# Rotary partner rows of the second block: copies inside SBUF in place of a permutation product

## The chip, the cores and the metric

One core of a Trainium2 chip runs two transformer blocks, each of two layers, in one launch. The metric is the device time of one execution in microseconds (us), the median of the runs of a kernel. Lower is better.

## The reference

The second block takes the hidden state `x` of 256 tokens x 1024 features. In each of its layers a normed `x` is multiplied by one wide matrix, and the columns are split: pool input, three convolution inputs, queries, keys and values of 12 heads of 64 features, and gates. The change touches what is done to queries and keys:

```python
ROT_DIM = HEAD_DIM // 4          # 16 of 64 features of a head are rotated

def apply_partial_rope(u, cos, sin):
    half = ROT_DIM // 2
    uf = u[..., :ROT_DIM].astype(jnp.float32)
    u1, u2 = uf[..., :half], uf[..., half:]
    rot = jnp.concatenate([u1 * cos - u2 * sin, u2 * cos + u1 * sin], axis=-1).astype(u.dtype)
    return jnp.concatenate([rot, u[..., ROT_DIM:]], axis=-1)
...
h = rmsnorm(x, norm_mix_pre[l])
a_in, b_x, b_b, b_c, q, k, v, gate_in = split_cols(h @ w_in[l], IN_SPLITS)
...
q = apply_partial_rope(q.reshape(b, s, ATTN_HEADS, HEAD_DIM), cos, sin)
k = apply_partial_rope(k.reshape(b, s, ATTN_HEADS, HEAD_DIM), cos, sin)
```

Each of the first 8 features of a head has a partner 8 features on. The rotated value is the feature times cosine plus its partner times sine, with a minus sign for the first 8. The other 48 features stay.

## The kernel before

Everything lies with features on the 128 partitions and the 256 tokens along the free axis. One tile of queries or keys holds two heads (partitions 0 to 63 and 64 to 127), so the rows that are rotated are partitions 0 to 15 and 64 to 79.

**The weights** stream from HBM in chunks of 128 x 1536 numbers (768 KB), in the order in which they are used. The SyncE queue (SP) issues all loads in order, into a ring of five raw buffers (`RAW = 5`, line 2592). The load of chunk c waits until chunk c - 5 is free. ScalarE copies a chunk into `weights_hi` in reduced precision (line 645), VectorE writes the rest `weights_lo = raw - weights_hi` (line 656) and so frees the raw buffer. GpSimd does this for chunks 0 and 1 of each layer (line 669). The halves have rings of four (`SPLIT = 4`), and a chunk is split about two chunks ahead of the products that use it.

**A job** is a product of the stream with an operand. TensorE does three matmuls for each block of 128 rows (low x high, high x low, high x high: lines 791, 793, 794 where features come out on partitions, 800, 802, 803 for values). Results go into a rotation of three PSUM banks. A chunk holds 12 blocks of 128 x 128.

**The order** is a list written out by hand, `order_b`. All engines walk through the same list, each doing its own part of an entry and waiting on semaphores for the others. The part around the change is

```python
order_b += [("job", "q0"), ("adds", "n1"), ("job", "k0"), ("mean", "n1"), ("job", "q1"), ("factor", "n1"), ("turn", "q0"), ("job", "k1"), ("turn", "k0"),
            ("mem_squares", 0), ("job", "q2"), ("turn", "q1"), ("job", "k2"), ("turn", "k1"), ("mem_mean", 0), ("job", "v0"), ("mem_factor", 0), ("turn", "q2"), ("job", "v1"), ("turn", "k2"),
            ("job", "a0"), ("job", "a1"), ("pool", 0), ...
```

Jobs `q0` to `k2` are six projections of 256 columns (16 blocks each). Job `q0` takes chunks 0 and 1, and `k0`, `q1`, `k1`, `q2`, `k2` end in chunks 3, 4, 5, 7 and 8. `v0` (512 columns of values) ends in chunk 11, `v1` in chunk 12, and `a0` begins there; `a0` and `a1` have blocks of 96 columns. ScalarE copies a projection from PSUM into `QKB` (mark `qk_raw`, line 2303). `factor n1` gives the cosine and sine rows `COSR` and `SINR`, scaled by the norm.

**A turn** is the rotation of one projection, two jobs after it. TensorE multiplies `QKB` by `turn_dil`, a 128 x 128 matrix of 0, 1 and -1 which puts the partner with its sign into each rotated row, and 0 into the others (line 2133, an ordinary f32 product with 512 columns). VectorE multiplies `QKB` by `COSR` (line 2495), the product by `SINR` into `T2` (line 2496), and adds (line 2500, mark `qk_rope`). There are six turns in each of the two layers. The first scores of the attention wait for the last, `k2`, well behind `v1`.

`T1` and `T2` are two tiles of 128 x 512 which also hold the hidden values of the feed-forward parts and the merge of the three branches.

Of the kernel before, what the change touches and what calls it, by code (L numbers as in the profile page):

```python
# [11 lines left out]
ALU = mybir.AluOpType  # L12
# [3 lines left out]
P = 128  # L16
# [3 lines left out]
DEPTH = 2  # L20
# [41 lines left out]
RAW = 5  # L62
# [9 lines left out]
    return np.cos(ang.astype(np.float64)).astype(np.float32), np.sin(ang.astype(np.float64)).astype(np.float32)  # L72


def turn(pairs):

    m = np.zeros((P, P), np.float32)
    for a, b in pairs:
        m[b, a] = -1.0
        m[a, b] = 1.0  # L80
    return m


def constants():

    cols = {}

    def put(name, a):
        full = np.zeros((P, a.shape[1]), np.float32)
        full[: a.shape[0]] = a  # L90
        cols[name] = full

    pos = np.arange(T)
    put("ident", np.eye(P, dtype=np.float32))
    put("ones", np.ones((P, P), np.float32))
    inv = np.zeros((P, 1), np.float32)
    freq = (np.float32(500000.0) ** (-np.arange(0, ROT, 2, dtype=np.float32) / np.float32(ROT))).astype(np.float32)
    for h in range(2):
        for i in range(ROT // 2):
            inv[h * DHD + i] = inv[h * DHD + ROT // 2 + i] = freq[i]  # L100
    put("inv_freq", inv)

    def tables(name, parts, size):

        c, s = np.ones((T, size), np.float32), np.zeros((T, size), np.float32)
        for r, dim, p in parts:
            co, si = rope_table(p, dim, 10000.0)
            h = dim // 2
            c[:, r:r + h] = c[:, r + h:r + dim] = co.T
            s[:, r:r + h], s[:, r + h:r + dim] = -si.T, si.T  # L110
        for what, a in (("cos_", c), ("sin_", s)):
            put(what + name, a.reshape(QT, P, size).transpose(1, 0, 2).reshape(P, QT * size))

    tables("dif", [(0, DIF_D, pos)], DIF_D)
    tables("gqa", [(0, GQA_D // 2, pos // GRID_W), (GQA_D // 2, GQA_D // 2, pos % GRID_W)], GQA_D)
    tables("mla", [(0, ROPE, pos)], ROPE)

    put("turn_dil", turn([(h * DHD + i, h * DHD + ROT // 2 + i) for h in range(2) for i in range(ROT // 2)]))

    mask = np.full((P, NG, QT, P), NEG, np.float32)  # L120
    t = P + np.arange(P)[:, None]
    for g, (window, dil) in enumerate(DILS):
        back = t - np.arange(T)[None, :]
        ok = (back >= 0) & (back % dil == 0) & (back <= (window // dil) * dil)
        mask[:, g] = np.where(ok, 0.0, NEG).reshape(P, QT, P)
    put("mask", mask.reshape(P, NG * T))
    cnt = np.stack([1.0 / np.minimum(np.arange(16) + 1, w).astype(np.float32) for w in POOLS]).astype(np.float32)
    put("inv_count", np.broadcast_to(cnt.reshape(1, -1), (P, NP_ * 16)))
    at, n = {}, 0
    for k, a in cols.items():  # L130
        at[k] = (n, n + a.shape[1])
        n += a.shape[1]
    return at, np.ascontiguousarray(np.concatenate(list(cols.values()), 1))
# [275 lines left out]
def transformer(nc, known, stream_a, jobs_a, stream_b, jobs_b, const_at,  # L409
                x_in, mem_in, pos_in, w_a, w_b, gains_a, gains_b, consts, out):  # L410
    ctx = ExitStack()
    with ctx:
# [71 lines left out]
            return CM[:, a:b]  # L484

        ident, ones = const("ident"), const("ones")
        KB = (const_at["turn_dil"][0], consts.shape[1])
        CB = place("const_b", KB[1] - KB[0])

        def const_b(name):  # L490
# [6 lines left out]


        a1 = Area(arena)
        KA = (const_at["cos_dif"][0], const_at["turn_dil"][0])  # L500
        CA = a1.place("const_a", KA[1] - KA[0])

        def const_a(name):
# [76 lines left out]
                  for n, part in enumerate(("hi", "lo"))]  # L580
# [8 lines left out]
        ring = bank + score_bank + [out_bank]  # L589
        ring_free = {}  # L590

        arrived = {0: [ctx.enter_context(nc.semaphore(f"a_arrived{i}")) for i in range(RAW)],
                   1: [ctx.enter_context(nc.semaphore(f"b_arrived{i}")) for i in range(RAW)]}
        loaded = {n: ctx.enter_context(nc.semaphore(f"loaded_{n}"))
                  for n in ("x", "x_rest", "mem", "pos", "const", "const_a", "const_b", "gains_a", "gains_b", "rope_gains", "out", "out_rest")}
        per_slot = [[len(range(i, s.chunks, RAW)) for i in range(RAW)] for s in (stream_a, stream_b)]

        def arrival(b, l, c):
            return arrived[b][c % RAW], l * (16 * per_slot[b][c % RAW]) + 16 * (c // RAW + 1)


        class Plan:
# [1050 lines left out]
        def vector_a(dve, l):  # L1653
# [4 lines left out]
            for kind, name in order_a:  # L1658
# [76 lines left out]
                    nc.vector.tensor_copy(ROW[:, 48:50], pl.bank("lam_sum")[:, 0:2]).then_inc(*s.mark("lam_prod", 1))  # L1735
                elif kind == "tables":
                    vector_tables(dve, l)
                elif kind == "rope":
                    vector_rope(pl, dve, l, name)
                elif kind == "roots" and name in ("early", "late"):  # L1740
# [107 lines left out]
        for kind, name in order_b:  # L1848
# [4 lines left out]
            elif kind == "job" and name == "mv":  # L1853
                uses_b += [("mv", ("values_first", "mv")), ("mv_rest", ("values", "mv"))]
            elif kind == "job" and name not in WIDE:
                uses_b.append((name, free_b(name)))
            elif kind == "turn":
                uses_b.append((f"{name}_turn", ("qk_t2", name)))
        plan_b = Plan(1, B, stream_b, jobs_b, uses_b, {
            "x": (XH, XL, lambda k: ("norm_lo", ("n1", k))), "x2": (XH, XL, lambda k: ("norm_lo", ("n2", k))),  # L1860
            "x3": (XH, XL, lambda k: ("norm_lo", ("n3", k))), "mem": (MNH, MNL, lambda k: ("mem_lo", k)),
# [3 lines left out]
            "h": (HH2, HL2, lambda k: ("hidden_lo", k))}, ("ua", "ub", "ma", "mb", "mc"))  # L1865
        plan_b.of_pool = {0, 1}


        D_STEPS = [(h, m) for h in range(DH) for m in range(QT)]

# [240 lines left out]
        def tensor_b(pe, l):  # L2111
# [4 lines left out]
            for kind, name in order_b:  # L2116
# [9 lines left out]
                    first_products(pl, pe, l, name, first_of_b[name])  # L2126
                elif kind == "job":
                    products(pl, pe, l, name)
                elif kind == "turn":
                    at = qk_at(name)  # L2130
                    pe.wait_ge(*s.at(l, "qk_raw", name))
                    ps = start_use(pl, pe, l, f"{name}_turn")
                    nc.tensor.matmul(ps[:, :], const_b("turn_dil"), QKB[:, at:at + 2, :].rearrange("p a n -> p (a n)"),
                                     start=True, stop=True).then_inc(*s.mark("filled", f"{name}_turn"))
                elif kind == "dilated":
                    a, b, c = dil_phase(name)
                    if a is not None:
# [252 lines left out]
        def vector_b(dve, l):  # L2390
# [4 lines left out]
            for kind, name in order_b:  # L2395
# [32 lines left out]
                    vector_hidden2(dve, l, name)  # L2428
                elif kind == "ffn_lo":
                    vector_hidden2_lo(dve, l, name)  # L2430
                elif kind == "spread":
                    vector_post(pl, dve, l, name)
                elif kind == "mem_mean" and l == 0:
# [54 lines left out]
                            dve.wait_ge(*s.at(l, "merge_part" if b == 1 else "merged", i))  # L2488

                elif kind == "turn":  # L2490
                    at = qk_at(name)
                    q = QKB[:, at:at + 2, :]
                    dve.wait_ge(*s.own(l))
                    dve.wait_ge(*s.at(l, "filled", f"{name}_turn"))
                    nc.vector.tensor_tensor(q, q, twice(COSR), ALU.mult).then_inc(*s.mark("qk_t1", name))
                    nc.vector.tensor_tensor(two(T2[:, :]), two(pl.bank(f"{name}_turn")[:, :]), twice(SINR), ALU.mult)\
                      .then_inc(*s.mark("qk_t2", name))
                    dve.wait_ge(*s.at(l, "qk_t1", name))
                    dve.wait_ge(*s.at(l, "qk_t2", name))
                    nc.vector.tensor_tensor(q, q, two(T2[:, :]), ALU.add).then_inc(*s.mark("qk_rope", name))  # L2500
                elif kind == "pool":
                    vector_pool(dve, l, name)
                elif kind == "conv":
# [70 lines left out]

        @block.sync
        def _(sp):
            sp.dma_start(GA[:, :, :], gains_a[:, :, 0:na]).then_inc(loaded["gains_a"], 16)
            for b, pl, s, stream, src in ((0, plan_a, A, stream_a, w_a), (1, plan_b, B, stream_b, w_b)):
                if b == 1:
# [4 lines left out]
                for l in range(DEPTH):  # L2584
                    for c in range(stream.chunks):
# [3 lines left out]
                        else:  # L2589
                            sp.wait_ge(*s.at(l, *pl.raw_mark(c - RAW)))  # L2590
                        n = stream.used[c]
                        sp.dma_start(raw[c % RAW][:, 0:n], src[l, c, :, 0:n])\
                          .then_inc(arrived[b][c % RAW], 16)
                        if (b, l, c) == (0, 0, 0):
                            sp.dma_start(X[:, 0:KD // 2, :], x_in[:, 0:KD // 2, :]).then_inc(loaded["x"], 16)
                            sp.dma_start(X[:, KD // 2:, :], x_in[:, KD // 2:, :]).then_inc(loaded["x_rest"], 16)
# [153 lines left out]
```

## Time and profile before

| What | Value |
|---|---|
| Median of the runs | 1689.45 us |
| Runs | 1692.49, 1687.24, 1689.45 us |
| Profiled execution: span from the first to the last instruction | 1685.7 us |
| Profiled execution: its own time | not listed apart from its span |
| Median less the span | 3.75 us |
| TensorE matmul busy | 1646.5 us (98%) |
| VectorE busy | 1204.1 us (71%) |
| ScalarE busy | 900.1 us (53%) |
| GpSimd busy | 114.5 us (7%) |

The second block runs from about 697 us on. Its first projections with their turns lie at 699 to 759 us in layer 0 and at 1190 to 1250 us in layer 1. Busy times of TensorE are those of overlapping matmuls whose ends are modelled, so starts are a better measure of its pace.

### The profile page before, as it was taken

The page shows a single profiled execution, that of the slowest core. Times are in us where ns is not written, and L with a number is a line of the kernel's source. Part 1 is how long each engine was busy: PE and PEld are TensorE (multiplying, and loading weights), DVE is VectorE, ACT ScalarE, POOL GpSimd, SP SyncE. Part 2 cuts the span into 40 slices and gives each one's busy share as a digit, 9 for nine tenths or more (in the row PEclk, how much of TensorE's full clock was granted, in tenths as well). Part 3 has the DMA queues.
Part 4 walks back from the last instruction along what each step waited for, and adds up shares of the span by engine and source line. Part 5 has one row for each costly group of instructions (what it writes and reads, how often), then busy time and mean ns, then how long its engine had stood idle before and what let it go on. Part 6 is the DMA issues. An engine that isn't in the chain of part 4 may idle for free.

```text
span 1685.7 us, 31906 instructions
## 1 busy us (share of the span) xinstructions
PE 1646.5 (98%) x13590; PEld 1584.5 (94%) x13590; DVE 1204.1 (71%) x1781; ACT 900.1 (53%) x1378; POOL 114.5 (7%) x72
## 2 busy tenths in 40 slices
PE   9988999999899999999999999999999999999997
PEld 9977999999789999989999989999899999899997
DVE  5887777557967776476858768983667768669963
ACT  5575644455775444544545765544435546656542
POOL 2010000020110000210000110001100001010000
PEclk9999999999999999999999999999999999999999
DMA  8323555553225555545345335554445445345650
GB/s 289 98 74 99 202 192 196 177 192 130 92 92 191 198 191 190 217 167 200 113 134 190 135 131 191 203 186 170 156 162 169 136 165 188 119 148 191 209 188 36
DMA packets 52830, 274.31 MB, mean 163 GB/s; under 512 B 6096, under 2 KB 6736, under 8 KB 52560
## 3 DMA queue, kind: packets, MB, share of 16 engines
q1 hardware_dynamic: 52544, 271.22, 46.9%
q8 instruction: 107, 1.75, 0.4%
q10 hardware_dynamic: 144, 1.05, 0.2%
q14 instruction: 35, 0.29, 0.1%
HBM read 271.19 MB, written 1.05 MB: 162 GB/s over the span
## 4 chain that ended last, share of the span: by engine, by line
PE 77%; DVE 15%; ACT 4%; issue 2%; DMA 1%; SPq 0%; ACTq 0%; DVEq 0%
PE bank L791 16%; PE bank L794 16%; PE bank L793 16%; DVE weights_lo L656 3%; PE scores L791 3%; PE scores L794 3%; PE scores L793 3%; PE heads L791 2%; PE heads L794 2%; PE heads L793 2%; DVE x_lo L938 1%; PE scores L1895 1%; ACT weights_hi L645 1%; ACT probs L1209 1%; PE heads L1923 1%
## 5 line engine op out<-in xcount | busy, mean ns | idle before, releaser
L656 DVE TENSOR_TENSOR weights_lo<-raw,weights_hi 128x1536 fp32r<-128x1536 f32 (+2 forms) x344 | 584.0, 1716 | 222.1 <-ACT weights_hi L645 221.7
L645 ACT ACTIVATE weights_hi<-raw 128x1536 fp32r<-128x1536 f32 (+4 forms) x352 | 499.8, 1440 | 171.4 <-PE bank L794 76.4
L791 PE MATMUL bank<-x_hi,weights_lo 128*128 128x256 f32 (+1 forms) x1588 | 445.7, 281 | 1.6 <-DVE weights_lo L656 1.6
L793 PE MATMUL bank<-x_lo,weights_hi 128*128 128x256 f32 (+1 forms) x1588 | 439.4, 277 | 0.0
L794 PE MATMUL bank<-x_hi,weights_hi 128*128 128x256 f32 (+1 forms) x1588 | 439.3, 277 | 0.0
L791 PEld LDWEIGHTS bank<-x_hi,weights_lo 128*128 128x128 f32 (+1 forms) x1588 | 296.6, 187 | 7.3 <-issue 4.3
L793 PEld LDWEIGHTS bank<-x_lo,weights_hi 128*128 128x128 f32 (+1 forms) x1588 | 296.9, 187 | 2.0 <-issue 2.0
L794 PEld LDWEIGHTS bank<-x_hi,weights_hi 128*128 128x128 f32 (+1 forms) x1588 | 296.5, 187 | 0.0
L791 PE MATMUL bank<-hidden_hi,weights_lo 128*128 128x256 f32 x692 | 191.5, 277 | 0.7 <-DVE hidden_lo L2240 0.7
L793 PE MATMUL bank<-hidden_lo,weights_hi 128*128 128x256 f32 x692 | 191.0, 276 | 0.0
L794 PE MATMUL bank<-hidden_hi,weights_hi 128*128 128x256 f32 x692 | 191.0, 276 | 0.0
L791 PEld LDWEIGHTS bank<-hidden_hi,weights_lo 128*128 128x128 f32 x692 | 129.9, 188 | 1.2 <-DVE hidden_lo L2240 1.1
L793 PEld LDWEIGHTS bank<-hidden_lo,weights_hi 128*128 128x128 f32 x692 | 129.9, 188 | 0.0
L794 PEld LDWEIGHTS bank<-hidden_hi,weights_hi 128*128 128x128 f32 x692 | 129.9, 188 | 0.0
L791 PE MATMUL scores<-x_hi,weights_lo 128*128 128x256 f32 x416 | 115.1, 277 | 0.9 <-DVE weights_lo L656 0.9
L793 PE MATMUL scores<-x_lo,weights_hi 128*128 128x256 f32 x416 | 114.9, 276 | 0.0
L794 PE MATMUL scores<-x_hi,weights_hi 128*128 128x256 f32 x416 | 114.9, 276 | 0.0
L850 POOL TENSOR_TENSOR squares<-squares 128x512 f32<-128x512 f32 x28 | 52.1, 1862 | 828.9 <-ACT squares L2169 637.7
L791 PEld LDWEIGHTS scores<-x_hi,weights_lo 128*128 128x128 f32 x416 | 78.1, 188 | 1.2 <-issue 1.2
L793 PEld LDWEIGHTS scores<-x_lo,weights_hi 128*128 128x128 f32 x416 | 78.1, 188 | 0.0
L794 PEld LDWEIGHTS scores<-x_hi,weights_hi 128*128 128x128 f32 x416 | 78.1, 188 | 0.0
L791 PE MATMUL heads<-x_hi,weights_lo 128*128 128x256 f32 x256 | 71.1, 278 | 0.4 <-DVE weights_lo L656 0.4
(428 smaller groups left out, 3445.7 us busy)
## 6 DMA issues: line engine op xcount, KB each, us to landing
raw<-in_w_b SPq DMA_DIRECT2D x194, 768.0 KB, 4.2
raw<-in_w_a SPq DMA_DIRECT2D x120, 768.0 KB, 4.3
raw<-in_w_a SPq DMA_DIRECT2D x16, 512.0 KB, 3.8
raw<-in_w_b SPq DMA_DIRECT2D x10, 512.0 KB, 4.0
raw<-in_w_b SPq DMA_DIRECT2D x2, 752.0 KB, 4.3
raw<-in_w_a SPq DMA_DIRECT2D x2, 736.0 KB, 8.8
raw<-in_w_b SPq DMA_DIRECT2D x2, 720.0 KB, 4.6
raw<-in_w_a SPq DMA_DIRECT2D x2, 672.0 KB, 7.4
```

The lines of the kernel that those rows point to most:

```text
L645: nc.scalar.activation(whi[c % SPLIT][:, 0:n], raw[c % RAW][:, 0:n], ACT.Copy).then_inc(*s.mark("weights_hi", c))
L656: nc.vector.tensor_tensor(wlo[c % SPLIT][:, 0:n], raw[c % RAW][:, 0:n], whi[c % SPLIT][:, 0:n].bitcast(F32), ALU.subtract).then_inc(*s.mar ...
L791: ins = nc.tensor.matmul(dst, wl, xh, start=start, stop=False, skip_group_check=skip)
L793: nc.tensor.matmul(dst, wh, xl, start=False, stop=False, skip_group_check=skip)
L794: ins = nc.tensor.matmul(dst, wh, xh, start=False, stop=stop, skip_group_check=skip)
L850: nc.gpsimd.tensor_tensor(sq[:, 0:2, :], sq[:, 0:2, :], sq[:, 2 * n:2 * n + 2, :], ALU.add).then_inc(*s.mark("sq_pairs", (tag, n)))
L938: nc.vector.scalar_tensor_tensor(out=XL[:, k, :], in0=X[:, k, :], scalar=gains(k), in1=XH[:, k, :].bitcast(F32), op0=ALU.mult, op1=ALU.sub ...
L1209: ins = nc.scalar.activation(PA[c][:, m, :], score_bank[c][:, m * T:(m + 1) * T], ACT.Exp, scale=f[:, m:m + 1], bias=ROW[:, r + m:r + m + ...
L1895: ins = nc.tensor.matmul(dil_scores(h, m, g), QKB[r, f // 2, m * P:(m + 1) * P], QKB[r, 6 + f // 2, 0:dil_tiles(m) * P], start=True, stop= ...
L1923: ins = nc.tensor.matmul(out_bank[rows, m * P:(m + 1) * P], VB[:, kt, f * DHD:(f + 1) * DHD], PTB[:, g * kts + kt, :], start=(n == 0), sto ...
```

## The change

The product with `turn_dil` and the matrix are gone. In its place small DMAs copy the partner rows inside SBUF into a tile that is zero elsewhere. For each projection there are four copies of 8 partitions x 512 numbers (16 KB): for each of the two heads the second 8 rows to the place of the first, and the reverse. The tiles are `T1` and `T2` in turn, which VectorE clears once per layer while the `down` job of the layer before runs. The minus sign moves into the frequencies: the first 8 rows of a head get a negated frequency, which leaves their cosine and negates their sine.

The copies go through SP. `swap_after` gives the place: behind the load of chunk c, where c - 5 is the last chunk of a projection. SP waits there for `qk_raw` of the projection and, from the third on, for `qk_rope` of the projection two before, which used the same tile. VectorE waits for the copies (`swap_arrival`) where it waited for the product. The two blocks' arrival semaphores become one set.

```diff
 def constants():
...
-            inv[h * DHD + i] = inv[h * DHD + ROT // 2 + i] = freq[i]
+            inv[h * DHD + i], inv[h * DHD + ROT // 2 + i] = -freq[i], freq[i]
...
-    put("turn_dil", turn([(h * DHD + i, h * DHD + ROT // 2 + i) for h in range(2) for i in range(ROT // 2)]))
...
-        KB = (const_at["turn_dil"][0], consts.shape[1])
+        KB = (const_at["mask"][0], consts.shape[1])
...
         def arrival(b, l, c):
-            return arrived[b][c % RAW], l * (16 * per_slot[b][c % RAW]) + 16 * (c // RAW + 1)
+            before = b * DEPTH * per_slot[0][c % RAW]
+            return arrived[c % RAW], 16 * (before + l * per_slot[b][c % RAW] + c // RAW + 1)
...
+                elif kind == "root_table" and name == "down" and l == DEPTH - 1:
+                    vector_clear_swapped()
...
-            elif kind == "turn":
-                uses_b.append((f"{name}_turn", ("qk_t2", name)))
...
+        SWAPPED = (T1, T2)
+        swapped = [ctx.enter_context(nc.semaphore(f"swapped{i}")) for i in range(2)]
+        SWAP_PARTS = [(h * DHD + a, h * DHD + ROT // 2 - a) for h in range(2) for a in (0, ROT // 2)]
+
+        def vector_clear_swapped():
+
+            for tile in SWAPPED:
+                nc.vector.memset(tile[:, :], 0.0)
+
+        def swap_arrival(l, n):
+
+            return swapped[n % 2], 16 * len(SWAP_PARTS) * (l * (len(QK_B) // 2) + n // 2 + 1)
+
+        def sync_swap(sp, l, n):
+
+            s, name = B, QK_B[n]
+            at = qk_at(name)
+            sp.wait_ge(*s.at(l, "qk_raw", name))
+            if n >= 2:
+                sp.wait_ge(*s.at(l, "qk_rope", QK_B[n - 2]))
+            for dst, src in SWAP_PARTS:
+                sp.dma_start(SWAPPED[n % 2][dst:dst + ROT // 2, :], QKB[src:src + ROT // 2, at:at + 2, :].rearrange("p a n -> p (a n)"))\
+                  .then_inc(swapped[n % 2], 16)
...
-                elif kind == "turn":
-                    at = qk_at(name)
-                    pe.wait_ge(*s.at(l, "qk_raw", name))
-                    ps = start_use(pl, pe, l, f"{name}_turn")
-                    nc.tensor.matmul(ps[:, :], const_b("turn_dil"), QKB[:, at:at + 2, :].rearrange("p a n -> p (a n)"),
-                                     start=True, stop=True).then_inc(*s.mark("filled", f"{name}_turn"))
...
+                elif kind == "root_table" and name == "down" and l < DEPTH - 1:
+                    vector_clear_swapped()
...
                 elif kind == "turn":
-                    at = qk_at(name)
-                    q = QKB[:, at:at + 2, :]
-                    dve.wait_ge(*s.own(l))
-                    dve.wait_ge(*s.at(l, "filled", f"{name}_turn"))
+                    at, n = qk_at(name), QK_B.index(name)
+                    q, partner = QKB[:, at:at + 2, :], two(SWAPPED[n % 2][:, :])
+                    dve.wait_ge(*swap_arrival(l, n))
                     nc.vector.tensor_tensor(q, q, twice(COSR), ALU.mult).then_inc(*s.mark("qk_t1", name))
-                    nc.vector.tensor_tensor(two(T2[:, :]), two(pl.bank(f"{name}_turn")[:, :]), twice(SINR), ALU.mult)\
-                      .then_inc(*s.mark("qk_t2", name))
+                    nc.vector.tensor_tensor(partner, partner, twice(SINR), ALU.mult).then_inc(*s.mark("qk_t2", name))
                     dve.wait_ge(*s.at(l, "qk_t1", name))
                     dve.wait_ge(*s.at(l, "qk_t2", name))
-                    nc.vector.tensor_tensor(q, q, two(T2[:, :]), ALU.add).then_inc(*s.mark("qk_rope", name))
+                    nc.vector.tensor_tensor(q, q, partner, ALU.add).then_inc(*s.mark("qk_rope", name))
...
         @block.sync
         def _(sp):
+            swap_after = {plan_b.last_chunk(name): n for n, name in enumerate(QK_B)}
...
                         sp.dma_start(raw[c % RAW][:, 0:n], src[l, c, :, 0:n])\
-                          .then_inc(arrived[b][c % RAW], 16)
+                          .then_inc(arrived[c % RAW], 16)
+                        if b == 1 and c - RAW in swap_after:
+                            sync_swap(sp, l, swap_after[c - RAW])
```

## Rows read from the trace of the kernel before

**Rows 1.** The page's busy times: us, share of the span, instructions.

```profile
PE 1646.5 (98%) x13590; PEld 1584.5 (94%) x13590; DVE 1204.1 (71%) x1781; ACT 900.1 (53%) x1378; POOL 114.5 (7%) x72
```

**Rows 2.** The page's chain that ended last, shares by engine.

```profile
PE 77%; DVE 15%; ACT 4%; issue 2%; DMA 1%; SPq 0%; ACTq 0%; DVEq 0%
```

**Rows 3.** The two stretches: PE, PEld, DVE, ACT, POOL; granted clock, DMA share, GB/s.

```profile
697.00:762.00 65.00, 64.17 (x477) 59.12 (x477) 49.53 (x59) 32.06 (x40) 12.12 (x8) 1.00 0.57 197
1190.00:1252.00 62.00, 61.20 (x435) 55.06 (x435) 44.48 (x56) 27.19 (x29) 5.15 (x3) 1.00 0.48 165
```

**Rows 4.** All waits of TensorE from 697 to 762: us, times, longest.

```profile
PE bank L741 <- DVE x L1718: 0.8, 1, 0.8
```

**Rows 5.** The chain in order of time, products on line 2133: start, us.

```profile
717.54 0.86 PE bank L2133 x2
...
730.37 0.86 PE bank L2133 x2
...
1246.84 0.86 PE bank L2133 x2
```

**Rows 6.** TensorE's timeline around one product: start, us.

```profile
723.47 0.28 PE L793 MATMUL bank<-x_lo,weights_hi 128*128 128x256 f32 x1
723.58 0.28 PE L794 MATMUL bank<-x_hi,weights_hi 128*128 128x256 f32 x1
723.70 1.02 PE L2133 MATMUL bank<-qk_b,const_b 128*128 128x512 f32 x2
...
724.67 0.28 PE L793 MATMUL bank<-x_lo,weights_hi 128*128 128x256 f32 x1
```

**Rows 7.** VectorE's timeline: the rope's sum for `q0`.

```profile
720.15 0.69 DVE L2500 TENSOR_TENSOR qk_b<-qk_b,t 128x512 f32<-128x512 f32 x1
```

**Rows 8.** VectorE's idle time in `down`, in brackets, with its releaser.

```profile
684.11 0.69 DVE L1718 TENSOR_TENSOR x<-x,bank 128x512 f32<-128x512 f32 x1 [3.46 <-PE bank L794]
...
1183.19 0.42 DVE L871 TENSOR_TENSOR squares<-squares 128x256 f32<-128x256 f32 x1 [9.96 <-ACT squares L2169]
```

**Rows 9.** SP's queue: loads 10, 11 and 13; landing of the 15 loads from 697 to 762.

```profile
713.65 0.33 SPq L2592 DMA_DIRECT2D raw<-in_w_b  x1
...
715.38 0.33 SPq L2592 DMA_DIRECT2D raw<-in_w_b  x1
...
730.25 0.33 SPq L2592 DMA_DIRECT2D raw<-in_w_b  x1
...
DMA to landing us min/median/max: 3.9/4.3/6.2
```

**Rows 10.** The DMA view, smallest transfers: count, KB each, median us to landing.

```profile
raw<-in_w_a SPq DMA_DIRECT2D x2, 256.0 KB, 2.6
...
raw<-in_w_a SPq DMA_DIRECT2D x2, 96.0 KB, 1.9
...
gains_a<-in_gains_a SPq DMA_DIRECT2D x1, 30.0 KB, 2.3
```

**Rows 11.** ScalarE's timeline: `q0` and `k0` copied out, chunk 7 split.

```profile
706.24 0.57 ACT L2303 ACTIVATE qk_b<-bank 128x512 f32<-128x512 f32 x1
...
711.03 0.60 ACT L2303 ACTIVATE qk_b<-bank 128x512 f32<-128x512 f32 x1 [1.46 <-PE bank L794]
...
717.63 1.48 ACT L645 ACTIVATE weights_hi<-raw 128x1536 fp32r<-128x1536 f32 x1
```

**Rows 12.** VectorE's timeline: splits of chunk 7, and of chunks 8 and 9.

```profile
720.76 1.75 DVE L656 TENSOR_TENSOR weights_lo<-raw,weights_hi 128x1536 fp32r<-128x1536 f32 x1
...
727.98 4.99 DVE L656 TENSOR_TENSOR weights_lo<-raw,weights_hi 128x1536 fp32r<-128x1536 f32 x2 [0.53 <-ACT weights_hi L645]
```

**Rows 13.** The chain and the timeline of TensorE: `v0` begins, `a0` begins.

```profile
737.89 0.34 PE scores L800
738.24 0.23 PE scores L802
...
756.78 0.28 PE L793 MATMUL bank<-x_lo,weights_hi 128*96 128x256 f32 x1
```

More of the change, by code:

```diff
@@ L72, in rope_table @@
     return np.cos(ang.astype(np.float64)).astype(np.float32), np.sin(ang.astype(np.float64)).astype(np.float32)
[L75 to L81, printed above, removed]
 def constants():
@@ L499, in transformer @@
         a1 = Area(arena)
-        KA = (const_at["cos_dif"][0], const_at["turn_dil"][0])
+        KA = (const_at["cos_dif"][0], const_at["mask"][0])
         CA = a1.place("const_a", KA[1] - KA[0])
@@ L590, in transformer @@
         ring_free = {}
-        arrived = {0: [ctx.enter_context(nc.semaphore(f"a_arrived{i}")) for i in range(RAW)],
-                   1: [ctx.enter_context(nc.semaphore(f"b_arrived{i}")) for i in range(RAW)]}
+        arrived = [ctx.enter_context(nc.semaphore(f"arrived{i}")) for i in range(RAW)]
         loaded = {n: ctx.enter_context(nc.semaphore(f"loaded_{n}"))
```

## Prediction

> **What bounds the kernel now.** I read the busy table first [rows 1]: TensorE is busy for 98% of the span. Then the chain that ended last [rows 2]: 77% of it is TensorE. Those are shares over the whole kernel, so I went to the two stretches where the rotary products lie, one for each layer of the second block, and read them in three views. The stretch table [rows 3] shows TensorE busy 64.2 of 65 us in layer 0 and 61.2 of 62 us in layer 1, at full granted clock, with VectorE at 49.5 and 44.5 and ScalarE at 32 and 27. The waits of TensorE in the layer 0 stretch [rows 4] hold one entry, 0.8 us at its very start, before `q0`. So TensorE sets the pace here and nothing else releases it late. Last, the chain inside these stretches [rows 5] contains each of the twelve products on line 2133 (six per layer; the first, the third and the last are shown), each at 0.86 us. The reader is to see that such a product isn't in the shadow of anything: it is a link of the chain.
>
> **What is removed.** One product has two passes. In TensorE's timeline [rows 6] the ordinary matmuls start 0.115 us apart (723.47 on L793, 723.58 on L794). The product starts at 723.70, and the second matmul behind it (L793) at 724.67. Without the product the L791 matmul would start at 723.70 and L793 at 723.81, so the product costs 724.67 - 723.81 = 0.86 us, which is what the chain shows. The recorded durations (0.59 us for one pass) overlap and can't be added. Twelve products: 12 x 0.86 = 10.3 us, 5.15 in each layer. With them go six uses of the three PSUM banks in each layer, which only relaxes the rotation, since TensorE waits for no bank there [rows 4].
>
> **What is added to VectorE: nothing on the path.** The sine product on L2496 reads its partner from SBUF now; the same operation with all its data in SBUF took 0.69 us (the sum on L2500 [rows 7]). Two clears of 128x512 per layer come while `down` runs. The trace has no clear of that shape; next to it stands that sum of 128x512 with 0.69 [rows 7], so a pair costs between nothing and 1.4 us, and I take 1.4. Their cover is VectorE's idle time in `down`: 9.96 us before L871 in layer 0 of the second block, and 3.46 before the `down` sum of the first block's last layer [rows 8]. Uncovered they would cost 2 x 1.4 = 2.8 us. Const_b becomes 64 KB smaller, long before its first use; zero.
>
> **What is added to the queue.** Per layer 6 sets of 4 copies, 48 copies in all, of 8 rows x 2 KB each. They are put into SP's in-order queue behind the load of chunk c+5, where c is the last chunk of the projection, and SP waits there for the projection's copy out of PSUM (`qk_raw`) and, from the third set on, for the rope two before. Queued behind that wait are the weight loads, and behind these ScalarE's and VectorE's splits, and TensorE. The projections end in chunks 1, 3, 4, 5, 7, 8, so the sets stand ahead of loads 7, 9, 10, 11, 13 and 14. The trace has no copy inside SBUF. Its issue I take as that of a load, 0.33 us [rows 9]; a set occupies SP for s = 1.3 us. The lower end is nothing. Its landing I bound below by the smallest DMAs, 2.3 us for 30 KB and 1.9 us for 96 KB [rows 10], and above by the 6.2 us of a load among others [rows 9]. I take 2.3 us for a lone copy, the nearest in bytes.
>
> Layer 0 step by step, the tighter one. `q0` is copied out by 706.8 [rows 11], so load 7 goes at about 708.2. ScalarE splits chunk 7 at 717.6 [rows 11]. Set `k0` leaves at 711.6. Set `q1` waits for the rope of `q0`, which ends at 720.8 [rows 7]; load 10 moves from 713.65 [rows 9] to 722.2. The rope of `k0` follows the split that ends at 722.5 [rows 12], and ends at 724.6; set `k1` then goes, and load 11 moves from 715.4 [rows 9] to 726.0. The rope of `q1` starts after the split that ended at 733.0 [rows 12], one product earlier at 732.1, and ends at about 734.6; load 13 moves from 730.25 [rows 9] to 736, and load 14 from 733.0 to 740. That looks like a great delay. What counts is when TensorE wants the chunk. `v0` starts at 737.89 and has 6 matmuls of 0.23 us for each weight row block [rows 13]; seven blocks lie ahead of chunk 11: 737.9 + 9.7 = 747.6, less four removed products 744.2. Load 11 issued at 726.0 is ready after landing 4.3 (the median), the splits 1.5 and 1.75 [rows 9, 11, 12]: 733.6, so 10 us to spare. Chunk 13 is wanted in `a0` at about 753.3 (`a0` starts at 756.3, after 756.78 - 4 x 0.115 [rows 13], five blocks of 3 x 0.115, less 5.15); load 13 is ready by 743.6. Chunk 14 is wanted 5.5 us later, at 758.8, and ready by 747.5. All covered, at no cost. If the sets cost s each in place of 1.3, chunk 14 is ready at 729.7 + 4s, so TensorE waits once s exceeds 7.3 us.
>
> VectorE's waits for the sets are covered too: it comes to the rope of `k0` at 722.5 where the set left at 711.6, to that of `q1` at 732.1 where it left at 720.8, and to `k1` after 736 where it left at 724.6. Each has 10 us or more against a landing of 6.2.
>
> The Trainium skill, "DMA: Bandwidth & Descriptors", section "Rules for kernel authors", says that transfers under 64 KB pay mostly overhead and should be coalesced, and its section on the anatomy of one DMA gives 2.0 us as the fixed cost of each. It speaks against this change. The trace agrees on the size [rows 10]. If the sets' copies were paid one after another by that figure, as an estimate s = 8 us and the time 1684.7; if they overlap, the sum stays.
>
> **Two covers that shrink.** The splits of chunk 8 end at 730.25, when the load that waits for them goes [rows 9]. TensorE starts `k2` at 730.37 + 0.86 and uses chunk 8 24 matmuls later, at 734.0 [rows 5]: 3.7 us of cover. Two removed products lie between, so 2.0 us stay. In the stage behind, TensorE's work is unchanged and its feeders only shift with it.
>
> **The sum.** Span 1685.7 - 10.3 = 1675.4 us. Around it lie 3.75 us to the median of the runs (1689.45), which the change doesn't touch: 1679.1, say 1679.2. That is 0.61% less. About 0.3% (5 us) is what a measurement of this kernel can tell from no change; the three runs shown lie 5.3 us apart.
>
> **Rivals.**
> *Half is given back* (chance 0.10). Feeders that TensorE outruns: VectorE's two splits took 4.99 us in layer 0, against 1.75 for a single one just before [rows 12], and cover is down to 2.0 us. For it: the cover is the thinnest of the stage. Against: it is still positive, and the rope, which no longer waits for a product, lets VectorE reach its splits earlier. If the removed time comes back as waits on weights in layer 0 alone, 5.15 us are left: 1684.3.
> *The copies are served one after another* (0.06), the one on the slower side. The place is SP's queue ahead of loads 10 to 14. If the queue finishes one copy before it begins the next, s = 4 x landing. It takes hold at 7.3 us, 1.8 us per copy; from there each us of s costs 4 us, since four sets add up before chunk 14; the gain of 5.15 is used up at s = 8.6, or 2.15 us per copy. At 2.3 us (the 30 KB row) s = 9.2, lost 7.6 - 5.15 = 2.5 per layer: 1694.4; at 2.6 us (the 256 KB row [rows 10]) 12.4 - 5.15 = 7.3 per layer: 1704. Against: loads 10 and 11 were issued 1.7 us apart, and no load landed in under 3.9 us [rows 9], so the queue overlaps them.
> *The time doesn't follow* (0.04): the products were cheaper than their links, or another engine takes over at once: 1686 to 1689.
>
> **How the numbers follow.** The forecast has 0.80, with a range of its own of 1676.5 to 1682 (half the spread of the runs either way). The range over the cases goes from 1676 to the half given back, 1684.5; what it leaves out is the other two rivals and the tails. Faster by over 0.3% is below 1684.4: the forecast, and about half of the half given back: 0.86. Slower by over 0.3%, above 1694.5: half of the serial queue and an unforeseen stall: 0.05. The rest is 0.09.
>
> **What would show it.** In the changed profile, line 2133's product is gone, the stretch from `q0` to `a0` is 5.15 us shorter in each layer, and TensorE's waits there stay at about 1 us. SP's queue shows loads 10 and 11 some 9 to 10 us later against `q0`, and load 14 about 5 us, with copies landing 2 to 6 us after their issue. VectorE never idles for a copy. Wrong would be: waits of ScalarE's weights_hi on a raw load followed by TensorE's on weights_lo (queue), or of VectorE's rope on a copy (landing over 10 us), or a slot of the product that closes by less than 0.86 us.

## The result

The changed kernel is faster. Its first four executions have a median of 1676.16 us (1675.37 to 1676.89) beside 1690.3 us for the kernel before: a ratio of 0.991, with an interval of 0.9895 to 0.9924. Taken to the median shown before (1689.45), that is 1674.2 us, more of a gain than was forecast and just below the range. (The quotient of the two medians is 0.9916 and gives 1675.3, below the range too.) Two further comparisons of the same unedited pair, told below, gave 0.9948 and 0.9936. Over all fifteen executions of these three comparisons the median of the changed kernel is 1677.9 us.

The profiled execution took 1675.63 us, with a span of 1673.8. First the page: the busy times, and the chain by engine, which answer to [rows 1, 2].

```profile
span 1673.8 us, 31896 instructions
...
PE 1635.0 (98%) x13566; PEld 1579.1 (94%) x13566; DVE 1204.6 (72%) x1785; ACT 899.6 (54%) x1378; POOL 114.0 (7%) x72
...
PE 78%; DVE 15%; ACT 4%; issue 2%; ACTq 0%; DVEq 0%
```

TensorE is still the pace, with 24 matmul passes fewer (two for each of twelve products), and the other engines are where they were.

The same stretches as in [rows 3], now a little shorter, in the order PE, PEld, DVE, ACT, POOL, granted clock, DMA share, GB/s; then all waits of TensorE in each:

```profile
695.10:755.00 59.90, 59.07 (x468) 56.92 (x467) 47.80 (x59) 31.98 (x40) 11.73 (x8) 1.00 0.61 220
1182.80:1240.00 57.20, 56.41 (x423) 53.16 (x423) 43.75 (x56) 27.12 (x30) 5.14 (x3) 1.00 0.51 186
```

```profile
PE bank L730 <- DVE x L1707: 0.8, 1, 0.8
...
PE bank L730 <- ACT x_hi L895: 0.8, 2, 0.6
PE bank L780 <- DVE weights_lo L645: 0.5, 1, 0.5
```

The first wait is that of [rows 4]; no wait has come in the product's place; those of layer 1 (0.8 and 0.5 us) are in the trace of before too, on its lines L741 and L791. In TensorE's timeline where `k0` was turned, the matmuls run on without the hole of [rows 6]:

```profile
720.96 0.28 PE L780 MATMUL bank<-x_hi,weights_lo 128*128 128x256 f32 x1
721.07 0.28 PE L782 MATMUL bank<-x_lo,weights_hi 128*128 128x256 f32 x1
721.19 0.28 PE L783 MATMUL bank<-x_hi,weights_hi 128*128 128x256 f32 x1
```

Where did the 11.9 us between the two spans (1685.7 and 1673.8) come from? The first and the last copy of a layer's stage out of PSUM, of `q0` and of `a0`, are marks on ScalarE. Before, for `a0` in layer 0 (`q0` is the first line of [rows 11]) and for both in layer 1:

```profile
762.35 0.60 ACT L2309 ACTIVATE pool_in<-bank 96x512 f32<-96x512 f32 x1 [7.62 <-PE bank L794]
...
1197.37 0.57 ACT L2303 ACTIVATE qk_b<-bank 128x512 f32<-128x512 f32 x1
...
1253.23 0.60 ACT L2309 ACTIVATE pool_in<-bank 96x512 f32<-96x512 f32 x1 [7.62 <-PE bank L794]
```

After, in layer 0 and in layer 1:

```profile
704.38 0.57 ACT L2310 ACTIVATE qk_b<-bank 128x512 f32<-128x512 f32 x1
...
755.15 0.60 ACT L2316 ACTIVATE pool_in<-bank 96x512 f32<-96x512 f32 x1 [6.84 <-PE bank L783]
...
1190.21 0.58 ACT L2310 ACTIVATE qk_b<-bank 128x512 f32<-128x512 f32 x1
...
1241.27 0.60 ACT L2316 ACTIVATE pool_in<-bank 96x512 f32<-96x512 f32 x1 [6.72 <-PE bank L783]
```

In layer 0 the stage took 762.35 - 706.24 = 56.1 us before and takes 50.8: 5.3 us. In layer 1 it took 55.9 and takes 51.1: 4.8 us. Together 10.1 us against the 10.3 of the sum. In the two further profiled executions of the changed kernel (told below) the same marks give 51.6 and 51.1, so 9.3 us together: some 0.9 us of such a difference varies between executions. The stretch between the layers is 435.0 and 435.1 us, and what follows is 432.5 in both. The remaining 1.9 us were gained before `q0` (706.24 and 704.38), in the first block, where the change has tiles at other places, one set of arrival semaphores in place of two, and the first pair of clears at 653 us. The stretch table says what most of them are. Before:

```profile
30.00:50.00 20.00, 20.00 (x163) 20.00 (x162) 11.18 (x23) 6.58 (x26) 0.00 (x0) 0.91 0.60 198
...
140.00:150.00 10.00, 7.21 (x49) 6.21 (x48) 9.51 (x20) 3.21 (x5) 0.00 (x0) 0.91 0.21 57
```

After:

```profile
30.00:50.00 20.00, 20.00 (x174) 19.86 (x173) 12.57 (x27) 8.74 (x39) 0.00 (x0) 1.00 0.56 195
...
140.00:150.00 10.00, 7.18 (x60) 6.34 (x59) 8.82 (x18) 3.20 (x10) 0.00 (x0) 1.00 0.29 97
```

The third number from the end is the granted clock. The execution of before fell twice from 2.4 to 1.2 GHz, for a mean of 0.91 over 20 us and over 10 us, where that of after didn't, and in the first stretch TensorE issued 163 matmuls in place of 174. Matched instruction by instruction on ScalarE, the kernel before lies 0.1 us behind at 35 us and 1.65 at 50, so the first drop is worth most of the 1.9. The second falls where TensorE is busy for 7.2 of 10 us, and is worth 0.3. From 200 us to `q0` the distance stays at 1.9, through the clears. Such drops come and go between executions of one kernel: the four of after had mean clocks of 0.998 (spans 1673.8 and 1673.6) and 0.996 (1675.1 and 1674.9).

### The profile page after: what moved, and what is told of

Same layout as the page of the kernel before. It is cut to its first block, busy times and chain, and to the rows that moved or that the text cites. A ratio compares the mean times of both kernels' runs of the same rounds, so it can differ in the third digit from the quotient of the medians.

```text
span 1673.8 us, 31896 instructions
## 1 busy us (share of the span) xinstructions
PE 1635.0 (98%) x13566; PEld 1579.1 (94%) x13566; DVE 1204.6 (72%) x1785; ACT 899.6 (54%) x1378; POOL 114.0 (7%) x72
## 3 DMA queue, kind: packets, MB, share of 16 engines
q8 instruction: 107, 1.75, 0.4%
## 4 chain that ended last, share of the span: by engine, by line
PE 78%; DVE 15%; ACT 4%; issue 2%; ACTq 0%; DVEq 0%
PE bank L780 16%; PE bank L783 16%; PE bank L782 16%; DVE weights_lo L645 3%; PE scores L780 3%; PE scores L783 3%; PE scores L782 3%; PE heads L780 2%; PE heads L783 2%; PE heads L782 2%; DVE x_lo L927 1%; ACT probs L1198 1%; PE bank L706 1%; PE scores L1908 1%; PE heads L1936 1%
## 5 line engine op out<-in xcount | busy, mean ns | idle before, releaser
L782 PE MATMUL bank<-x_lo,weights_hi 128*128 128x256 f32 (+1 forms) x1588 | 439.7, 277 | 0.0
L782 PEld LDWEIGHTS bank<-x_lo,weights_hi 128*128 128x128 f32 (+1 forms) x1588 | 297.1, 187 | 0.1
L782 PE MATMUL bank<-hidden_lo,weights_hi 128*128 128x256 f32 x692 | 191.0, 276 | 0.0
L782 PEld LDWEIGHTS bank<-hidden_lo,weights_hi 128*128 128x128 f32 x692 | 129.9, 188 | 0.0
L782 PE MATMUL scores<-x_lo,weights_hi 128*128 128x256 f32 x416 | 115.0, 276 | 0.0
L782 PEld LDWEIGHTS scores<-x_lo,weights_hi 128*128 128x128 f32 x416 | 78.2, 188 | 0.0
```

What stands on the lines that cost most here:

```text
L782: nc.tensor.matmul(dst, wh, xl, start=False, stop=False, skip_group_check=skip)
```

## The experiments

**The pair again.** The kernel before and the changed one, unedited, on one chip.

> The kernel before once more, unedited, for the span and granted clock of each of its executions. Theory 1 (the change is worth its products, 10.3 us, and the rest of the 14 us between the medians is how the kernel before varies from execution to execution, by short drops of the granted clock): spans from 1684 to 1690 us, the longer ones with a lower mean clock. Theory 2 (something else in the change, placement of tiles or semaphores, is worth 3 to 4 us): spans all near 1688 with a clock like the changed kernel's.

> The changed kernel once more, unedited. Theory 1: some executions near 1679 us, the median 10 to 11 us under that of the kernel before on the same chip. Theory 2: 1675.4 to 1677 again, 14 us under the kernel before.

Before: 1687.73 us (1685.78 to 1691.18 over 11 executions), spans 1684.0 to 1689.4. Beside it stand 23 more executions of the same kernel, with a median of 1688.23 us, to which the ratios of this comparison are taken. After: 1678.55 us (1676.37 to 1684.93 over 6), ratio 0.9948 (0.9931 to 0.9965). In each of these executions the time is 1.8 us more than the span (1687.49 and 1685.7, 1684.93 and 1683.1). Theory 1 holds in its main part, but the mean clock doesn't order the spans: before has 1684.2 at 0.998 and 1688.3 at 0.997. A second thing varies.

The profiled execution of after was its slowest, 1684.93 us, with TensorE's waits as they were. Fifty us in the feed-forward part of each of the second block's layers show the reason. In the kernel before:

```profile
1045.00:1095.00 50.00, 50.00 (x444) 50.00 (x443) 47.65 (x70) 28.62 (x34) 0.00 (x0) 1.00 0.61 202
1535.00:1585.00 50.00, 50.00 (x444) 50.00 (x443) 47.66 (x70) 28.65 (x34) 0.00 (x0) 1.00 0.60 202
```

In the changed one, this execution:

```profile
1045.00:1095.00 50.00, 50.00 (x427) 50.00 (x426) 47.49 (x70) 28.28 (x33) 0.00 (x0) 1.00 0.61 204
1535.00:1585.00 50.00, 50.00 (x427) 50.00 (x426) 47.52 (x69) 27.81 (x32) 0.00 (x0) 1.00 0.61 206
```

Both are wholly busy at full clock, but with 427 matmuls for 444: one each 0.117 us in place of 0.113. By the same match of ScalarE's instructions this costs 3.2 us in each layer, which is the distance of this execution (1684.93 us) from the median (1678.55). The first profiled execution of the same kernel had 444 in 50 us of that part in layer 0. So it is neither the change nor its copies.

**The product put back, idle.** The changed kernel with the twelve products at their old places, their result unread.

```diff
+            elif kind == "turn":
+                uses_b.append((f"{name}_turn", ("filled", f"{name}_turn")))
...
+                elif kind == "turn":
+                    at = qk_at(name)
+                    pe.wait_ge(*s.at(l, "qk_raw", name))
+                    ps = start_use(pl, pe, l, f"{name}_turn")
+                    nc.tensor.matmul(ps[:, :], ident, QKB[:, at:at + 2, :].rearrange("p a n -> p (a n)"),
+                                     start=True, stop=True).then_inc(*s.mark("filled", f"{name}_turn"))
...
                     dve.wait_ge(*swap_arrival(l, n))
+                    dve.wait_ge(*s.at(l, "filled", f"{name}_turn"))
```

> The changed kernel with the twelve products put back as idle work: TensorE multiplies QKB by the identity at the old place, in a bank of the rotation, VectorE waits for it, nobody reads the result; the copies stay. Theory 1: 10.3 us over the changed kernel, so within 1 us of the kernel before on the same chip. Theory 2: also 10.3 us over the changed kernel, but 3 to 4 us under the kernel before, since placement and semaphores stay those of the change.

1689.11 us, ratio to the kernel before 1.0003 (0.9992 to 1.0015), and 10.6 us over the changed kernel beside it. With copies, clears, tile places and semaphores of the change, but with the product, the time of before is back. This speaks against theory 2, by which it would be 3 to 4 us faster than the kernel before: the interval leaves room for 1.3 us of that. By this comparison nothing but the product is worth more than that.

**The product twice.** The same with the matmul issued twice at each turn.

> The changed kernel with the idle product issued twice at each turn: 24 products. Theory 1 (each is a link of the chain worth its slot of 0.86 us): 20.6 us over the changed kernel, so 10.3 us over the kernel before: 1698. Rival (part of the product's cost was the break in the stream, not its slot): less than 10 us over the kernel before, since the second product adds no further break.

1699.88 us, 9.7 us over the kernel before, ratio 1.0058 (1.0039 to 1.0077). The interval (6.6 to 13 us) holds both theories, since the rival asked for less than 10; the trace separates them:

```profile
724.63 0.28 PE L783 MATMUL bank<-x_hi,weights_hi 128*128 128x256 f32 x1
724.75 1.02 PE L2148 MATMUL bank<-qk_b,const 128*128 128x512 f32 x2
725.61 1.02 PE L2150 MATMUL bank<-qk_b,const 128*128 128x512 f32 x2
726.07 0.68 PE L780 MATMUL bank<-x_hi,weights_lo 128*128 128x256 f32 x1
726.59 0.28 PE L782 MATMUL bank<-x_lo,weights_hi 128*128 128x256 f32 x1
```

The second product starts 0.86 us behind the first. Without the two, L782 would start at 724.86, 1.73 us earlier, which is twice 0.86: the second costs what the first costs, and no share is left for a break in the stream.

**No copies.** The changed kernel with its copies left out, and with them the sine part of the rotation.

```diff
-                        if b == 1 and c - RAW in swap_after:
-                            sync_swap(sp, l, swap_after[c - RAW])
...
-                    dve.wait_ge(*swap_arrival(l, n))
+                    dve.wait_ge(*s.at(l, "qk_raw", name))
```

> The changed kernel without its 48 copies: the partner rows are taken as zero, so the sine part of the rotation is left out; VectorE waits for qk_raw instead. If the copies are hidden as predicted: within 0.5 us of the changed kernel. If they cost something on a queue or on VectorE: faster by that, 1 us or more.

1678.18 us, ratio 0.9937 (0.9923 to 0.9952), the changed kernel beside it 1678.55. The copies cost nothing that shows; the interval of the ratio is 2.5 us to either side.

**How much cover.** Sets of 8, 12 and 16 copies in place of 4; the added ones go where the sine is zero.

```diff
-        SWAP_PARTS = [(h * DHD + a, h * DHD + ROT // 2 - a) for h in range(2) for a in (0, ROT // 2)]
+        SWAP_PARTS = [(h * DHD + ROT * r + a, h * DHD + ROT // 2 - a) for r in range(2) for h in range(2) for a in (0, ROT // 2)]
```

> Each set has 8 copies in place of 4: the added ones put the same rows into rows 16 to 31 of the head's place, which are multiplied by a sine of zero. The profile of the changed kernel shows a copy every 0.67 us on SP, so a set would hold SP for 5.4 us in place of 2.7. Theory 1 (copies cost SP's time alone, and the weight loads behind them have cover up to 7.3 us for a set): within 2 us of the changed kernel, 1677 to 1681, with longer waits of ScalarE for raw loads. Rival (the changed kernel stands already at the end of its cover): 10 us or more over it, 1688 or above.

> Sets of 16 copies, 10.7 us each on SP. Theory 1: past the cover of 7.3 us by 3.4 us a set, four sets add up before chunk 14, so 13.7 us lost in each layer, 27 in all: about 1705, and TensorE waits for weights_lo behind late raw loads. Rival (copies are cheap whatever their number): under 1682.

Sets of 8: 1679.01 us, ratio 0.9933 (0.9919 to 0.9947), as the changed kernel. Sets of 16: 1731.58 us, ratio 1.0251 (1.0234 to 1.0268). That is 41.4 us over the kernel before, and some 52 over the changed kernel (which did not run beside it; taken at 10.6 us under the kernel before), where 27 were expected. ScalarE now waits 104 us for raw loads, VectorE's rope 30 us for copies, and TensorE 39 us for `weights_lo` (3.3 on the first of these lines in the changed kernel):

```profile
PE bank L780 <- DVE weights_lo L645: 21.7, 8, 6.0
PE scores L789 <- DVE weights_lo L645: 17.6, 4, 5.1
...
ACT weights_hi L634 <- DMA raw<-in_w_b: 104.0, 17, 10.5
DVE qk_b L2503 <- DMA t<-qk_b: 30.3, 7, 5.5
```

The account of the prediction was wrong past its threshold, so the size between was run:

> Sets of 12 copies, 8.0 us each on SP. Two readings of the 52 us that sets of 16 lost (27 in each layer) against nothing for sets of 8: (a) the account of the prediction, cover 7.3 us and 4 us lost for each us beyond, gives 3 us in each layer, 6 over the changed kernel, about 1684; (b) all six sets run in one closed series, each waiting for the rope two before and that for its copies, so 6 us are lost for each us of a set beyond about 6.2: 11 us in each layer, 22 over the changed kernel, about 1700.

1692.42 us, 14.5 over the changed kernel beside it (1677.9), between (a) and (b). SP's queue in layer 0 shows how the sets lie:

```profile
705.09 8.13 SPq L1879 DMA_DIRECT2D t<-qk_b  x12
713.27 0.92 SPq L2600 DMA_DIRECT2D raw<-in_w_b  x2
714.23 7.99 SPq L1879 DMA_DIRECT2D t<-qk_b  x12
722.27 0.44 SPq L2600 DMA_DIRECT2D raw<-in_w_b  x1
722.81 8.00 SPq L1879 DMA_DIRECT2D t<-qk_b  x12
...
739.80 1.37 SPq L2600 DMA_DIRECT2D raw<-in_w_b  x2
...
757.89 20.08 SPq L2600 DMA_DIRECT2D raw<-in_w_b  x10
```

All six sets run end to end from the copy-out of `q0`. I had counted four, from the rope of `q0`. Load 14 goes at 757.9, which is 705.1 + 6 x 8 + 4.8 for the loads between. With landing and splits of 7.55 us and chunk 14 wanted at 758.8 - 1.9 = 756.9 (this stage begins 1.9 us earlier than in the trace before), the cover ends at s = (756.9 - 7.55 - 4.8 - 705.1) / 6 = 6.6 us, and each us beyond costs 6: 8.5 us a layer for sets of 12, where 7.3 were measured, and 25 for sets of 16, where 26 were. That is worked out behind the run and fits both totals; it was not predicted.

For sets of 12 the trace names another chunk, though. TensorE doesn't wait behind 750 us, so not for chunk 14. It waits 1.1 us before 740, and 3.8 in `v0`, which chunk 11 ends:

```profile
744.10 1.48 ACT L634 ACTIVATE weights_hi<-raw 128x1536 fp32r<-128x1536 f32 x1 [6.76 <-DMA raw<-in_w_b]
...
745.62 1.76 DVE L645 TENSOR_TENSOR weights_lo<-raw,weights_hi 128x1536 fp32r<-128x1536 f32 x1 [2.29 <-ACT weights_hi L634]
...
747.43 0.79 PE L789 MATMUL scores<-weights_hi,x_lo 128*128 128x512 f32 x1 [3.84 <-DVE weights_lo L645]
```

Load 11 goes at 739.8, which is 705.1 + 4 x 8 + 2.7 for the loads between. With the 7.55 us it is ready at 747.35. It was wanted at 742.3 (the 744.2 of the prediction less 1.9), 5.05 us earlier, against waits of 4.9. So chunk 11 is late first, from s = (742.3 - 7.55 - 2.7 - 705.1) / 4 = 6.7 us on, and by 4 us for each us beyond. Chunk 14 would be late by the sum above, had that time not been lost already.

These waits are less than the loss. The rest is the clock, which falls when TensorE is starved (it was at 1.00 from 744 to 746, in the wait, and at 0.50 from 748 to 752):

```profile
740.00:750.00 10.00, 6.16 (x22) 4.71 (x21) 4.95 (x6) 2.94 (x2) 0.00 (x0) 0.83 0.55 176
750.00:760.00 10.00, 10.00 (x72) 9.90 (x72) 5.10 (x7) 1.49 (x1) 0.00 (x0) 0.83 0.43 115
```

A mean of 0.83 over 20 us is 6.8 us at 1.2 in place of 2.4 GHz, worth 3.4 us of full pace; 4.9 + 3.4 = 8.3 us. With sets of 16 the waits for weights in layer 0 are 9.3 + 8.8 = 18.1 us and the mean clock from 700 to 800 is 0.90, so 20 us at 1.2 GHz, worth 10: 28 us, and from the mark of `q0` to that of `a0` it took 78.5 us in place of 50.8.

**Another queue.** The copies issued by GpSimd, at its entry for the projection's job, in place of SP.

```diff
-                        if b == 1 and c - RAW in swap_after:
-                            sync_swap(sp, l, swap_after[c - RAW])
...
                 elif kind == "job":
                     pool_lo(pl, pool, l, pl.last_chunk(name) + 2)
+                    if pl is plan_b and name in QK_B:
+                        sync_swap(pool, l, QK_B.index(name))
```

> The same 48 copies, issued from GpSimd's queue at its entry for the projection, not from SP's. The weight loads 7, 9, 10, 11, 13 and 14 then go at their old times against q0 and ScalarE's waits of 5.8 us for raw loads in layer 0 go. Theory 1 (those waits were covered): the time of the changed kernel within 1 us, 1677 to 1680. Rival (the delay of the loads costs a part of the gain): 1 to 3 us faster than the changed kernel.

1684.65 us, ratio 0.9972 (0.9961 to 0.9984): neither theory. From 695 to 757 us ScalarE no longer waits for `raw<-in_w_b`, but a new wait has come to TensorE:

```profile
PE turned L935 <- DVE squares L863: 4.6, 2, 2.5
```

GpSimd also does the sums of squares for the norm `n1`, which lie behind `q0` in the order. They now wait for `q0`'s copy-out and the four copies, and start at 708.0 where they started at 703.6. Behind the wait in layer 0 the clock has a mean of 0.67 from 712 to 717, so 3.3 us at 1.2 GHz, worth another 1.7 us. GpSimd's timeline:

```profile
705.69 2.29 POOL L1879 DMA_DIRECT2D t<-qk_b  x4 [9.91 <-ACT qk_b L2310]
708.00 2.71 POOL L839 TENSOR_TENSOR squares<-squares 128x512 f32<-128x512 f32 x2
```

The next version issues the copies of `q0` behind these sums:

```diff
                     pool_norm(pl, pool, l, name)
+                    if pl is plan_b and name == "n1":
+                        sync_swap(pool, l, 0)
...
-                    if pl is plan_b and name in QK_B:
+                    if pl is plan_b and name in QK_B[1:]:
```

> The copies on GpSimd's queue as before, but those of q0 are issued behind the sums of n1 and not ahead of them. In the first GpSimd version these sums began 4.4 us later and TensorE waited 4.6 us for them. Theory: that wait was the whole loss, so the time returns to that of the changed kernel within 1 us. Rival (copies through GpSimd cost elsewhere too): 2 us or more over it.

> The changed kernel a third time, unedited, for the spread of its executions and as the base for the two others of this chip: 10 to 11 us under the kernel before, 1677 to 1680.

1678.08 us (ratio 0.9943, 0.993 to 0.9955) beside 1677.9 for the changed kernel (ratio 0.9936, 0.9922 to 0.995). That wait, with what the clock lost behind it, was the whole loss, and the longer cover of the weight loads is worth nothing here. No version tried beats the changed kernel.

## Why the prediction was right in its mechanism and short in its size

*The removed products: right.* 0.86 us each, 10.3 together: 10.1 us between the first two profiles and 9.3 in the further ones, 10.6 us by putting them back, 9.7 us by doubling them.

*The forecast time: the step that failed* is "Around it lie 3.75 us to the median of the runs (1689.45), which the change doesn't touch", with the range that was set around it. Wherever time and span of one execution are both listed, 1.75 to 1.89 us lie between them. The profiled execution of before then took some 1687.5 us, and the other 2 us of the 3.75 were the distance of a quick execution from the median of three. With 1.8 in place of 3.75 the sum gives 1677.2, and the median of the fifteen executions is 1677.9. So a part of the executions' spread was taken for a fixed cost.

That term alone doesn't explain the miss, since it stands on both sides of a comparison: 1679.1 is 1689.45 less 10.3, and the ratio stays 0.994 with either size. What put the result outside is the range's lower end, 3.2 us below the forecast, little more than half the spread of three executions. The executions of the changed kernel go from 1674.87 to 1684.93 us, and the three comparisons give 0.991, 0.9948 and 0.9936, which is 1674.2 to 1680.7 us on the base of 1689.45. In the first, a base on the high side (1690.3, against 1687.4 to 1690.2 in the three later ones) met four quick executions of the changed kernel, and the medians were 14.1 us apart. The medians of all executions on record, 61 of the kernel before (1688.2) and 15 of the changed one (1677.9), are 10.3 us apart; they come from several chips, so this is a middle and not a measurement.

Open is what sets one comparison apart from the next. The intervals of the first two (0.9895 to 0.9924, 0.9931 to 0.9965) don't even overlap, so an interval says less than it seems to, and it is luck that the forecast's 0.9939 lies as near to the later two as it does. Short drops of the clock and the two paces of TensorE are in the traces; that they make up the whole was not shown. Nothing in the change was found that gives the 4 us, and the rival that something else in it does was tested by the product put back.

*The copies hidden: right, with a term mis-sized.* SP's queue has, in the two layers together,

```profile
L1879 SPq DMA_DIRECT2D t<-qk_b x48: 624/629/782, 705.0 to 1221.8; - x48
```

so a copy occupies SP for 0.63 us, and the next begins 0.67 us behind it, where I took the load's 0.33. A set costs 2.7 us in place of 1.3. Load 14 went at 738.8 where it went at 733.0, 7.7 us later against `q0` (forecast 7), and load 10 at 721.7, 9.9 us later (forecast 8.5). ScalarE waited for raw loads 5.8 us in layer 0. The prediction had this as the first half of a sign of being wrong; the second half, waits of TensorE behind it, didn't come:

```profile
ACT weights_hi L634 <- DMA raw<-in_w_b: 5.8, 2, 4.2
```

TensorE didn't wait, because its cover was larger. Sets of 8 copies cost nothing either. Two slips in the prediction's own numbers changed little: its list of signs has load 14 later by about 5 us where its steps have 7, and by its own terms chunk 13 is wanted at 752.9 and chunk 14 at 758.4, not at 753.3 and 758.8 (with which the 6.6 us above become 6.5).

*The clears:* four of 0.485 us, 1.0 us for a pair where 1.4 was taken; covered.

*VectorE and the copies: right.* It never waited for one in the changed kernel. The trace gives no landing for the copies on SP; on GpSimd's queue it does:

```profile
DMA to landing us min/median/max: 1.8/2.0/5.2
```

The bounds of 1.9 to 6.2 us held but for 0.1 at the lower end. The 2.0 us that the Trainium skill gives as the fixed cost of one DMA ("DMA: Bandwidth & Descriptors", the section on the anatomy of one DMA) is the median of this row; the page gives it for DMAs that GpSimd issues, as these were. Its rule ("Rules for kernel authors") to coalesce transfers below 64 KB speaks against the change; here the overhead was paid by a queue that had time.

*Half given back:* did not happen. The splits of chunks 8 and 9 took 4.57 us, and TensorE didn't wait for them.

*The serial queue:* did not happen either. On GpSimd's queue copies were issued every 0.52 us and the median landed after 2.0, so they overlap. On SP's, with sets of 12, the third set began at 722.8, 17.7 us behind the first, though it waits for the rope that needs all of the first; 12 copies in series at 2.0 us would have taken 24. But the price of the rival was wrong: its four sets in series were counted from the rope of `q0`. Once sets are that long, four stand in a row from the copy-out of `q0` to load 11, and six to load 14. Sets of 8.0 us already lose more than the products gave (ratio 1.0033, 1.0023 to 1.0043).

## What to carry to other kernels

On an engine that is the chain, removed work is worth its slot, read from starts of neighbours and not from recorded durations; put it back idle, and double it, to be sure. Work handed to an in-order queue costs what is queued behind it: count every item from the first that can be late, and look on each engine for other work, like the norm's sums on GpSimd, before choosing the place. Take time and span from the same execution, and the spread from more than three, before a forecast is given in tenths of a per cent; and repeat the comparison, since the intervals of two of one pair didn't overlap here.

## What the runs showed of the hardware that was not expected

*Two paces of the same matmul stream.* At a granted clock of 1.00 and without waits, TensorE issues the 128x256 matmuls of a long stretch either each 0.113 us (444 in 50 us) or each 0.117 us (427), in different executions of one kernel. Both occur in short stretches of one execution too: in the first profile of the changed kernel ten matmuls from 710.82 to 712.00 us start 0.118 apart, and those from 720.73 to 721.75 each 0.113. What sets it was not found.

*A starved TensorE pays twice.* The granted clock fell to 1.2 GHz behind waits of a few us: with sets of 12 behind the wait of 3.84 us shown above, and with sets of 16 copies the mean over 35 us of layer 0 was 0.83. It fell without such a wait too: in the kernel before TensorE is wholly busy from 30 to 41.6 us at 1.00, and from 41.6 to 45 us the mean is 0.62. What brought that on was not found.

```profile
735.00:770.00 35.00, 26.19 (x133) 22.85 (x132) 11.37 (x12) 6.55 (x6) 0.00 (x0) 0.83 0.36 113
```

*A copy inside SBUF is dearer to its issuer than a load from HBM:* 0.63 us of SP for 16 KB, 0.33 for 768 KB (0.44 for a lone load behind a set of copies), and 0.52 on GpSimd for the 16 KB. Whether the source or the 8 rows make it so was not tried.
